# Adding the experts' outputs to the token rows as whole rows of 4 KB instead of quarter rows of 1 KB

## The diff under test

`scale_y` makes four operations of 32 partitions instead of one of 128. Each takes one column quarter of the block in PSUM and writes it beside the others, so that the block stands as 32 rows of 1024 values on 32 partitions. The scatter-add then has 32 pieces of 4 KB, with the token numbers themselves as row numbers. These are kept in the partitions of the tokens and moved by VectorE copies of 32 partitions; the small matmul spreads only the weights over the quarters.

```diff
-    ysb = [reg_h[:, 2048 + 256 * r:2304 + 256 * r] for r in range(3)]
+    yrows = reg_h[0:SLOTS, 2048:3072]
+    ysb = [yrows[BLK * r:BLK * r + BLK, :] for r in range(3)]
...
-    acc_dram = nc.dram_tensor("moe_rows", [(T + NPAD) * 4, 256], F32, kind="Internal").ap()
-    acc_rows = acc_dram.rearrange("(t j) c -> t (j c)", j=4)
+    acc_rows = nc.dram_tensor("moe_rows", [T + NPAD, D], F32, kind="Internal").ap()
...
             def add_rows(r, ids, n):
                 pool.wait_ge(y_ready[r], n + 1)
                 pool.nop().then_inc(settled, 1)
-                pool.indirect_dma_start(acc_dram, bass.IndirectOffsetOnAxis(ap=ids, axis=0), ysb[r], None,
-                                        bounds_check=(T + NPAD) * 4 - 1, compute_op=ALU.add
+                pool.indirect_dma_start(acc_rows, bass.IndirectOffsetOnAxis(ap=ids, axis=0), ysb[r], None,
+                                        bounds_check=T + NPAD - 1, compute_op=ALU.add
                                         ).then_inc(added[r], 16)
...
-                add_rows(FIRST, sidx[:, 0:1], e + 1)
-                add_rows(LAST, sidx[:, 1:2], e + 1)
+                add_rows(FIRST, sidx[0:BLK, 0:1], e + 1)
+                add_rows(LAST, sidx[0:BLK, 1:2], e + 1)
                 with pool.If(mids > 0):
-                    add_rows(MID, sidx_m, m0 + mids)
+                    add_rows(MID, sidx_m[0:BLK, :], m0 + mids)
...
             def scale_y(r, w, before_, n):
                 dve.wait_ge(dn_done[r], n)
                 dve.wait_ge(spent[r], before_ + 1)
-                dve.scalar_tensor_tensor(ysb[r], ps[Y_BANK[r]][:, 0:256], w, gate2q, ALU.mult, ALU.mult
-                                         ).then_inc(y_ready[r], 1)
+                for j in range(4):
+                    q = slice(32 * j, 32 * j + 32)
+                    ins = dve.scalar_tensor_tensor(ysb[r][:, 256 * j:256 * j + 256], ps[Y_BANK[r]][q, 0:256], w[q, :],
+                                                   gate2q[q, :], ALU.mult, ALU.mult)
+                ins.then_inc(y_ready[r], 1)
 
-            def slot_columns(n):
+            def slot_columns(n, held=sidx_held):
                 dve.wait_ge(spread_done, n)
-                at = ps[Y_BANK[LAST]][:, 256:262].rearrange("p (r n) -> p r n", r=3)
-                dve.tensor_tensor(sidx_next, at[:, :, 0], jcol.broadcast_to([P, 3]), ALU.add)
-                dve.tensor_copy(wcol_next, at[:, :, 1]).then_inc(spread_read, 1)
+                dve.tensor_copy(sidx_next[0:SLOTS, :], held[0:SLOTS, :])
+                dve.tensor_copy(wcol_next, ps[Y_BANK[LAST]][:, 256:259]).then_inc(spread_read, 1)
...
-                dve.tensor_copy(sidx, sidx_next)
+                for r in range(3):
+                    dve.tensor_copy(sidx[0:BLK, r:r + 1], sidx_next[BLK * r:BLK * r + BLK, :])
                 dve.tensor_copy(wcol, wcol_next).then_inc(cols_moved, 1)
...
             def indices(...):
...
+                if held is not None:
+                    then2(dve.tensor_copy(held[R, :], row_[R, :]))
                 then2(dve.tensor_copy(ids[R, :], src))
```

More of the change, by code:

```diff
@@ L146, in build @@
     xTx = reg_h[:, 1792:2048].rearrange("p (k s) -> p k s", k=KD)
-    ysb = [reg_h[:, 2048 + 256 * r:2304 + 256 * r] for r in range(3)]
-    spread = reg_h[0:SLOTS, 2816:3200].rearrange("p (r m) -> p r m", r=3)
+    yrows = reg_h[0:SLOTS, 2048:3072]
+    ysb = [yrows[BLK * r:BLK * r + BLK, :] for r in range(3)]
+    spread = late[0:SLOTS, 2048:2432].rearrange("p (r m) -> p r m", r=3)
     glu = [reg_x[:, 1024 * r:1024 * r + 256] for r in range(3)]
@@ L156, in build @@
     rows = reg_v[:, 2048:2048 + (NE + 2) * 12].bitcast(BF16).rearrange("p (e i n) -> p e i n", e=NE + 2, i=NT)
-    slots = reg_h[:, 3200:3200 + T + 2 * BLK]
+    slots = reg_h[:, 3072:3072 + T + 2 * BLK]
     rank1 = reg_q[:, 4096:4096 + (NE + 2) * NT].rearrange("p (e i) -> p e i", i=NT)
     onehot = reg_q[:, 4232:4424].bitcast(BF16).rearrange("p (i s) -> p i s", i=NT)
-    onehot_x = reg_h[:, 3776:3968].bitcast(BF16).rearrange("p (i s) -> p i s", i=NT)
+    onehot_x = reg_h[:, 3648:3840].bitcast(BF16).rearrange("p (i s) -> p i s", i=NT)
     bias_rows = reg_q[:, 4484:4485 + NE]
@@ L163, in build @@
     table = tiny(5 * NE, I32).rearrange("p (n e) -> p n e", n=5)
-    idxs = tiny(6); idxs_x = tiny(6); bw = tiny(2); bw_x = tiny(2); itmp = tiny(2); itmp_x = tiny(2)
+    idxs = tiny(6); idxs_x = tiny(6); bw = tiny(1); bw_x = tiny(1); itmp = tiny(2); itmp_x = tiny(2)
     epscol = tiny(1); ones32 = tiny(BLK)
     part_sum = mix[:, :, 512:1024]
-    gidx = tiny(1, I32); gidx_x = tiny(1, I32); padrow = tiny(1); jcol = tiny(1)
-    sidx_next = tiny(3, I32); wcol_next = tiny(3)
+    gidx = tiny(1, I32); gidx_x = tiny(1, I32); padrow = tiny(1)
+    sidx_new = tiny(1); sidx_held = tiny(1); sidx_next = tiny(1, I32); wcol_next = tiny(3)
     sidx = tiny(3, I32); wcol = tiny(3)
-    sidx_m = tiny(1, I32); wcol_m = tiny(1)
+    sidx_x = tiny(1); sidx_m = tiny(1, I32); wcol_m = tiny(1)
     acc = ring[:, 0:4096].rearrange("p (i d) -> p i d", i=NT)
@@ L319, in _ @@
             sp.wait_ge(zeros_made, 1)
-            sp.dma_start(acc_dram[4 * T:, :].rearrange("(n p) c -> p n c", p=P),
+            sp.dma_start(acc_rows[T:, :].rearrange("t (j c) -> (t j) c", j=4).rearrange("(n p) c -> p n c", p=P),
                          zeros.unsqueeze(1).broadcast_to([P, NPAD * 4 // P, 256])).then_inc(acc_set, 16)
@@ L410, in _ @@
                                              ).then_inc(mods_spread, 1)
-            for j in range(4):
-                then(pool.memset(jcol[32 * j:32 * j + 32, :], float(j)))
-            then(pool.iota(padrow, [[0, 1]], base=4 * T, channel_multiplier=4, allow_small_or_imprecise_dtypes=True))
+            then(pool.iota(padrow, [[0, 1]], base=T, channel_multiplier=1, allow_small_or_imprecise_dtypes=True))
             then(pool.memset(rank1[:, NE:NE + 2, :], 0.0))
@@ L487, in _ @@
                         with pool.Fori(0, more) as i:
-                            add_rows(MID, sidx_m, m0 + i + 1)
+                            add_rows(MID, sidx_m[0:BLK, :], m0 + i + 1)
                             settle(MID, m0 + i + 1)
@@ L975, in make_pick, with indices @@
                 dve.tensor_copy(pick, bias_rows[:, bass.ds(e, 1)].broadcast_to([P, BLK])).then_inc(pick_ready, 1)
-            def indices(rows_n, src, ids, bw_, tmp, gi, step, step_sem, ready):
+            def indices(rows_n, src, ids, bw_, row_, tmp, gi, step, step_sem, ready, held=None):
                 count_ = [0]
                 R = slice(0, rows_n)
+                steps = 5 if held is not None else 4
                 def then2(ins):
@@ L984, in then2 @@
                     ins.then_inc(step_sem, 1)
-                    dve.wait_ge(step_sem, step * 4 + count_[0])
+                    dve.wait_ge(step_sem, step * steps + count_[0])
+                if held is not None:
+                    then2(dve.tensor_copy(held[R, :], row_[R, :]))
                 then2(dve.tensor_copy(ids[R, :], src))
-                dve.tensor_reduce(bw_[R, 1:2], ids[R, 2:5], AX.X, ALU.add)
+                dve.tensor_reduce(bw_[R, 0:1], ids[R, 2:5], AX.X, ALU.add)
                 dve.scalar_tensor_tensor(tmp[R, 1:2], ids[R, 5:6], 1.0, padrow[R, :], ALU.subtract, ALU.mult)
                 then2(dve.scalar_tensor_tensor(tmp[R, 0:1], ids[R, 1:2], float(P), ids[R, 0:1], ALU.mult, ALU.add))
-                then2(dve.scalar_tensor_tensor(bw_[R, 0:1], tmp[R, 0:1], 4.0, tmp[R, 1:2], ALU.mult, ALU.subtract))
+                then2(dve.tensor_tensor(row_[R, :], tmp[R, 0:1], tmp[R, 1:2], ALU.subtract))
                 then2(dve.scalar_tensor_tensor(tmp[R, 0:1], ids[R, 5:6], -8.0 * T, tmp[R, 0:1], ALU.mult, ALU.add))
-                assert count_[0] == 4
+                assert count_[0] == steps
                 dve.tensor_scalar(gi[R, :], tmp[R, 0:1], 8.0 * T, None, ALU.add).then_inc(ready, 1)
@@ L1029, in gather_indices @@
                 dve.wait_ge(gathered, n * 16)
-                indices(SLOTS, ps[7][0:SLOTS, 384:390], idxs, bw, itmp, gidx, n, idx_step, gidx_ready)
+                indices(SLOTS, ps[7][0:SLOTS, 384:390], idxs, bw, sidx_new, itmp, gidx, n, idx_step, gidx_ready, sidx_held)
             def xt_copy(n):
@@ L1040, in _ @@
             dve.wait_ge(lists_ready, 1)
+            then(dve.memset(sidx_new, 0.0))
             make_onehot(0, None)
@@ L1043, in _ @@
             dve.wait_ge(idx_done, 1)
-            indices(SLOTS, ps[7][0:SLOTS, 384:390], idxs, bw, itmp, gidx, 0, idx_step, gidx_ready)
+            indices(SLOTS, ps[7][0:SLOTS, 384:390], idxs, bw, sidx_new, itmp, gidx, 0, idx_step, gidx_ready, sidx_held)
             make_onehot(1, 1)
-            slot_columns(1)
+            dve.wait_ge(gidx_ready, 1)
+            slot_columns(1, sidx_new)
             cnt = ps[2][0:1, P:P + NE]
@@ L1086, in _ @@
                     dve.wait_ge(spent[MID], m0 + 1)
-                    dve.tensor_copy(sidx_m, sidx[:, 2:3])
```

(11 more changed lines are left out.)

## The computation

```python
def moe_ffn(h, w_router, b_router, w_gu, b_gu, w_dn, b_dn):
    tokens = h.reshape(-1, d)                                  # 512 x 1024
    logits = tokens @ w_router + b_router
    top_logits, top_idx = lax.top_k(logits, TOP_K)             # 4 of 32
    top_w = jax.nn.softmax(top_logits, axis=-1)
    ...
    def expert_block(args):
        xb = tokens[tok_b]
        gu = xb @ w_gu[e] + b_gu[e]                            # 1024 x 2048, 8 MB
        glu = jnp.minimum(gu[:, :D_FF], SWIGLU_LIMIT)
        lin = jnp.clip(gu[:, D_FF:], -SWIGLU_LIMIT, SWIGLU_LIMIT)
        act = glu * jax.nn.sigmoid(SWIGLU_ALPHA * glu) * (lin + 1)
        y = act @ w_dn[e] + b_dn[e]                            # 1024 x 1024, 4 MB
        return y * w_b[:, None]
    ...
    return jax.ops.segment_sum(y, row_tok, num_segments=n_tok)

x = x + gate2 * moe_ffn(h, ...)
return rms_norm(x, g_final)
```

## The kernel as it stood

| | before |
|---|---|
| median of 3 runs | 1435.6 us (1435.04 to 1437.57) |
| the profiled execution | 1435.58 us, span 1433.7 us |
| TensorE matmuls busy | 1263.2 us, 88% |
| VectorE busy | 461.1 us, 32% |
| GpSimd busy | 213.6 us, 15% |
| chain that ended last | PE 46%, DMA 43%, DVE 6% |
| scaling one block on VectorE (L1011), 128x256 | 79 times, mean 484 ns |
| issuing one scatter-add on GpSimd (L450) | 79 times, mean 1550 ns; 8.6 us from issue to landing |
| issuing one gather of 96 rows on GpSimd (L444) | 34 times, mean 1078 ns |

### One profiled run, no edit

How to read it: one execution, slowest core, us unless ns; L and a number is a source line. 1 busy time by engine, 2 the same in 40 slices (tenths; PEclk the granted TensorE clock), 3 DMA queues, 4 the chain that set the end, 5 groups by cost and what they waited for, 6 DMA issues and landing times.

```text
span 1433.7 us, 34156 instructions
## 1 busy us (share of the span) xinstructions
PE 1263.2 (88%) x12684; PEld 554.5 (39%) x12685; DVE 461.1 (32%) x1498; ACT 213.1 (15%) x489; POOL 213.6 (15%) x180
## 2 busy tenths in 40 slices
PE   5999997983799999999898999988799999879993
PEld 2356555442333443433333333333333334323331
DVE  3359786344122222322122213222122222211222
ACT  3023334110010111110010101111111101000112
POOL 0000350211111111112111111111111121111111
PEclk9999999995999999999999999999999999999997
DMA  9937107332899999999999999999999999999994
GB/s 320 382 102 243 52 1 295 153 149 100 330 370 398 400 396 357 399 392 389 397 397 399 392 403 394 395 403 389 391 396 397 390 391 396 396 396 399 393 409 145
DMA packets 90363, 476.54 MB, mean 332 GB/s; under 512 B 12880, under 2 KB 25568, under 8 KB 39040
## 3 DMA queue, kind: packets, MB, share of 16 engines
q1 hardware_dynamic: 70720, 449.35, 78.9%
q0 software_dynamic: 15184, 18.76, 6.6%
q10 hardware_dynamic: 4432, 8.09, 1.6%
HBM read 464.09 MB, written 17.04 MB: 336 GB/s over the span
## 4 chain that ended last, share of the span: by engine, by line
PE 46%; DMA 43%; DVE 6%; issue 4%; SPq 1%; ACT 1%; POOLq 0%; DVEq 0%; ACTq 0%
PE ps L1134 42%; DMA ring<-in_w_gu 21%; DMA ring<-in_w_dn 20%; DVE reg_x L845 1%; PE ps L1467 1%; DMA ring<-in_w_ada 1%; PE ps L1414 1%; PE ps L1256 1%; DVE small L811 0%; DVE ring L1127 0%; DMA ring<-moe_rows 0%; DVE ring L790 0%; SPq L337 0%; DMA reg_h<-h_rows,small 0%; DVE ring L813 0%
## 5 line engine op out<-in xcount | busy, mean ns | idle before, releaser
L1134 PE MATMUL ps<-ring,reg_h 128*32 128x512 f32 (+2 forms) x5312 | 666.3, 596 | 22.8 <-DMA ring<-in_w_gu 22.6
L1134 PEld LDWEIGHTS ps<-ring,reg_h 128*32 128x32 f32 (+1 forms) x5312 | 202.2, 115 | 399.4 <-issue 383.1
L1134 PE MATMUL ps<-ring,reg_x 128*32 128x256 f32 x5056 | 294.4, 383 | 2.5 <-DMA ring<-in_w_dn 2.5
L1134 PEld LDWEIGHTS ps<-ring,reg_x 128*32 128x32 f32 x5056 | 152.1, 111 | 112.1 <-DMA ring<-in_w_dn 5.8
L450 POOL DMA_INDIRECT moe_rows<-reg_h,small x79 | 122.4, 1550 | 271.7 <-issue 145.5
L643 ACT ACTIVATE reg_x<-reg_x 128x256 f32<-128x256 f32 x79 | 32.9, 417 | 752.8 <-DVE reg_x L998 752.8
L444 POOL DMA_INDIRECT reg_h<-h_rows,small x34 | 36.6, 1078 | 648.6 <-PE ps L1414 356.1
L1011 DVE SCALAR_TENSOR_TENSOR reg_h<-ps,small,mod 128x256 f32<-128x256 f32 x79 | 38.2, 484 | 257.2 <-PE ps L1134 249.1
L1134 PE MATMUL ps<-reg_h,ring 128*128 128x512 f32 (+1 forms) x272 | 96.3, 605 | 4.1 <-DVE mod L864 2.9
L998 DVE TENSOR_SCALAR reg_x<-ps 128x256 f32<-128x256 f32 x79 | 33.4, 423 | 191.7 <-PE ps L1134 190.5
L987 DVE COPY small<-ps 96x6 f32<-96x6 f32 x34 | 5.4, 160 | 277.7 <-PE ps L1134 277.7
(11 more groups left out here) (225 smaller groups left out, 816.2 us busy)
## 6 DMA issues: line engine op xcount, KB each, us to landing
ring<-in_w_gu SPq DMA_DIRECT2D x256, 1024.0 KB, 8.2
ring<-in_w_dn SPq DMA_DIRECT2D x128, 1024.0 KB, 7.2
ring<-in_w_ada SPq DMA_DIRECT2D x16, 1024.0 KB, 5.0
ring<-in_w_ada SPq DMA_DIRECT2D x14, 512.0 KB, 12.7
ring<-in_w_in SPq DMA_DIRECT2D x16, 448.0 KB, 9.9
ring<-in_w_out SPq DMA_DIRECT2D x8, 512.0 KB, 7.4
reg_x<-in_x SPq DMA_DIRECT2D x4, 512.0 KB, 8.7
reg_q<-in_x ACTq DMA_DIRECT2D x1, 2048.0 KB, 15.3
```

The source lines that it names most:

```text
L1134: return pe.matmul(o, l, r, start=start, stop=stop, **kw)
```

## On the chip

Run time stayed within half a per cent, down by 0.32%.

The changed kernel took 1428.74 us (median of 20 runs, 1423.54 to 1434.03), the kernel before 1434.14 us (20 runs beside them, 1428.88 to 1438.71). The ratio is 0.9968 with a 95% interval of 0.9956 to 0.998: 4.6 us less, between 2.9 and 6.3. The profiled execution took 1428.52 us with a span of 1426.7 us.

What follows compares the result with a forecast made beforehand. TensorE and the weight stream bind the expert loop in turns; 0.4 us per block over 18 experts of 2.5 blocks gives 18 us at most, counted as 12, less 2 at the end: 10 us less, 1425 us (1412 to 1438).

Steps and rivals of the forecast that it cites:

- Direction and place: Expert loop, DMA-bound stretches (some 590 of 1054 us): fewer scatter-add packets shorten each expert's period; 0.74 for faster.
- the packet of 4 KB: Scatter-add on the DMA engines: a 4 KB packet takes 165 to 220 ns, saving about 0.4 us per block.
- The named danger: Scatter-add: an adding packet of 4 KB takes four times one of 1 KB; slower in any way had 0.16.
- The price of the 1 KB packet: GpSimd queue before the change: about 100 ns per packet, so eight on each engine make 0.8 us per scatter-add.
- The discount for TensorE: DMA-bound stretches: TensorE, busy 30 of 33 us, takes over in some, so 18 us at most counts as 12.
- VectorE off the path but for the end: Scaling: 1.45 us more per block, off the path in the loop; behind the last block net 2 us.
- Few engines for 32 partitions: Scatter-add: few of 16 engines carry the 32 rows, 1.3 us instead of 0.8, about 1455 us; slower overall had 0.16.

## Review

### Why the prediction was right, and where a term was off

- **Direction and place: right.** The prediction said that the weight stream binds about half of the expert loop and that the scatter-adds take time of the same DMA engines, so that fewer packets make each expert's period shorter. Two experts' periods in those stretches went from 33.00 and 33.81 us to 32.71 and 33.50 us, the weights of the last 30 experts arrived in 997.5 us instead of 1003.9, and the kernel went from 1434.14 to 1428.74 us (ratio 0.9968, 0.9956 to 0.998). With all else of the change kept, but each block added by four DMAs of 1 KB pieces, the gain was gone: 1443.22 us, of which 9.6 us is the longer end, and the loop 2.0 us longer than before (-1.6 to 5.6).
- **The main cause of the 4.6 us** is that an added row of 4 KB takes 0.336 us on its DMA engine where four added quarters of 1 KB took 4 x 0.105 = 0.42 us. A block costs all 16 engines 0.67 us instead of 0.84. For 79 blocks that is 13.4 us of DMA time, and TensorE waited 7.5 us less for weights (44.2 to 36.7). Behind the last block 1.0 us was lost, so the timed gain inside the loop is 5.6 us, 0.42 us for each us of DMA time (0.29 to 0.54).
- **Mis-sized: the packet of 4 KB.** The prediction took its price from the packets of weights, 165 to 220 ns, and so a saving of 0.4 us per block; it was 0.17. This is the main reason why it forecast 10 us less and 4.6 were measured: with 0.17 in its place, the same sum (18 experts of 2.5 blocks, a third off for TensorE, 2 us lost at the end) gives 3 us. Weights are written and not added. With the rows written over instead of added a row did take 0.167 us, and the kernel 1412.14 us, ratio 0.9857 to the kernel before where the changed one has 0.9968, so about 16 us less than the changed one. The adding doubles the price of a 4 KB packet, and this the weight packets could not show. The named danger, that an adding packet of 4 KB takes four times one of 1 KB, was nearly what happened: it took 3.2 times as long.
- **The price of the 1 KB packet: right by luck.** The 100 ns were the mean of all packets on GpSimd's queue. These are packets of 4 bytes (12 ns), added pieces of 1 KB (105 ns) and gathered rows of 4 KB (209 ns), and the mean of the mix happens to be near the middle one.
- **The discount for TensorE: not settled by the change, and too large for the runs without the add.** The prediction cut 18 us to 12, since TensorE would take over in some stretches, which is 0.38 us in the loop for each us of DMA time saved; without the cut it is 0.56. The change gave 0.42 (0.29 to 0.54). With the add left out in the kernel before, 40 us of DMA time went away and 21.8 us of the loop (23.5 us in all, of which the end 1.7), which is 0.55. A kernel with the whole change and the add left out gained 20.6 us in the loop for the 40, which is 0.52. So the cut made the forecast smaller where the packet's price made it larger, and the two errors partly made up for each other.
- **VectorE off the path but for the end: the end right in kind, the loop not settled.** Forecast was 2 us net at the end; the end grew by 1.0 us (7.1 to 8.1), as the issue on GpSimd also got shorter. The prediction put the loop's part at nothing. With only the four operations put in, the kernel took 5.7 us more (2.7 to 8.6), of which the end explains 1.3, so 4.4 us (1.4 to 7.3) fell inside the loop. With three more operations per block, whose results nothing reads, it took 4.0 us more (1.4 to 6.6), and with six 3.9 (1.3 to 6.3), of which the end explains 1.2 and 3.0. So the part in the loop doesn't grow when the delay is doubled, and with the add left out the kernel with all else of the change has a loop only about 1 us longer than the one without it, though this is uncertain by some 4 us. The traces show no such cost that stands out of their spread. Whether some 2 us in the loop come with any delay, or with the split into parts of 32 partitions, stays open. Without such a cost the rate of 0.56 makes 7.5 us in the loop out of the 13.4, less 1.0 at the end 6.5 us, just above the measured 2.9 to 6.3; some 2 us lost to VectorE would close the gap.
- **Few engines for 32 partitions: did not happen.** The prediction named the danger that 32 rows on 32 partitions are carried by few of the 16 DMA engines, with 1455 us. With nothing added, rows from 32 partitions and quarters from 128 landed in 5.8 and 6.0 us, and the weights of 30 experts arrived in 981.3 and 980.5 us.

### What to carry to other kernels

Price a DMA that adds from other DMAs that add: here, bytes and packet count both mattered, and larger pieces were worth 4.6 us, while leaving the add out was worth 23.5 us in the kernel before and some 16 us in the changed one. In a loop bound in part by a weight stream, engine time saved on another queue comes back only in part, here 0.42 to 0.55 us in the loop for each us. The stream's share of the chain (0.56) was near this, but is a rough guide: it went from 56 to 74% between traces with nearly the same DMA work. A VectorE operation split by partitions cost its full time for each part (479 ns for 32 partitions, 484 for 128), and that is paid at least once, behind the last block.

### What the hardware showed that was not expected

- Pieces of 1 KB that were written went four to a packet (7600 packets on the queue), pieces of 1 KB that were added went one to a packet (15184), from the same instruction with and without the add.
- An added 4 KB packet took 0.336 us on its engine, a written one 0.167 us. An added 1 KB packet took 0.105 us.
- The add also lengthened the issue on GpSimd: 1550 against 985 ns for 128 pieces of 1 KB, 1315 against 882 ns for 32 rows of 4 KB. The number of pieces mattered less there than the add.
